# A stick-breaking attention loop: masks, value products and buffers rearranged on one core

**Profile.** How to read it: one execution, slowest core, us unless ns; L and a number is a source line. 1 busy time by engine, 2 the same in 40 slices (tenths; PEclk the granted TensorE clock), 3 DMA queues, 4 the chain that set the end, 5 groups by cost and what they waited for, 6 DMA issues and landing times.

```text
span 2627.5 us, 46136 instructions
## 1 busy us (share of the span) xinstructions
PE 2441.3 (93%) x19281; PEld 2308.1 (88%) x19281; DVE 1402.6 (53%) x1698; ACT 780.8 (30%) x834; POOL 462.8 (18%) x351
## 2 busy tenths in 40 slices
PE   6999999977989999999999999979889788999997
PEld 6999999864669999999999999768687767999997
DVE  4443444777825442445433446686777777443444
ACT  3222223134422221223222224342324323222221
POOL 2000012853202000012000011140503255000003
PEclk9999999977999999999999999989889898999998
DMA  3323326552412323223333323232222312223321
GB/s 115 96 82 95 95 72 183 171 166 75 143 58 66 95 80 112 80 76 108 88 88 101 83 80 103 65 100 65 89 77 73 91 59 82 81 84 109 83 79 63
DMA packets 409468, 243.97 MB, mean 93 GB/s; under 512 B 11346, under 2 KB 386458, under 8 KB 409296
## 3 DMA queue, kind: packets, MB, share of 16 engines
q1 hardware_dynamic: 408887, 242.05, 32.3%
q10 hardware_dynamic: 460, 0.20, 0.0%
HBM read 228.29 MB, written 14.58 MB: 92 GB/s over the span
## 4 chain that ended last, share of the span: by engine, by line
PE 79%; DVE 12%; POOL 4%; ACT 2%; issue 2%; DMA 1%; SPq 0%; ACTq 0%; DVEq 0%; POOLq 0%
PE PS L242 68%; POOL prod L802 3%; DVE xcs L1958 2%; PE PS L1012 2%; DVE cbuf L1190 1%; PE PS L895 1%; PE PS L1760 1%; DVE wl L219 1%; PE PS L974 1%; PE PS L1631 1%; PE PS L956 1%; PE PS L1723 1%; DVE dec L2085 1%; PE PS L1663 1%; PE PS L905 1%
## 5 line engine op out<-in xcount | busy, mean ns | idle before, releaser
L242 PE MATMUL PS<-hh,wh 128*128 128x260 f32 x3792 | 778.4, 287 | 23.9 <-DVE hl L284 12.4
L242 PE MATMUL PS<-hh,wl 128*128 128x260 f32 x3792 | 770.6, 285 | 0.0
L242 PE MATMUL PS<-hl,wh 128*128 128x260 f32 x3792 | 769.4, 285 | 0.0
L242 PEld LDWEIGHTS PS<-hh,wh 128*128 128x128 f32 x3792 | 592.4, 191 | 43.6 <-issue 37.8
L242 PEld LDWEIGHTS PS<-hh,wl 128*128 128x128 f32 x3792 | 590.7, 190 | 0.2
L242 PEld LDWEIGHTS PS<-hl,wh 128*128 128x128 f32 x3792 | 590.1, 190 | 0.2
L219 DVE TENSOR_TENSOR wl<-raw,wh 128x2048 fp32r<-128x2048 f32 (+2 forms) x195 | 445.8, 2286 | 175.1 <-ACT wh L215 175.0
L215 ACT ACTIVATE wh<-raw 128x2048 fp32r<-128x2048 f32 (+2 forms) x195 | 354.6, 1818 | 347.0 <-PE PS L242 311.7
L275 POOL TENSOR_TENSOR sqr<-xT 128x520 f32 (+1 forms) x48 | 52.6, 1095 | 1538.5 <-DVE xT L610 1410.1
L242 PE MATMUL PS<-hid_l,wh 128*128 128x260 f32 x1408 | 283.5, 283 | 0.0
L242 PE MATMUL PS<-hid_h,wl 128*128 128x260 f32 x1408 | 283.3, 282 | 0.0
(11 more groups left out here) (272 smaller groups left out, 2580.3 us busy)
## 6 DMA issues: line engine op xcount, KB each, us to landing
raw<-in_ffn_gate_dram SPq DMA_DIRECT2D x88, 512.0 KB, 4.0
raw<-in_ffn_up_dram SPq DMA_DIRECT2D x88, 512.0 KB, 5.2
raw<-in_ffn_down_dram SPq DMA_DIRECT2D x64, 384.0 KB, 4.0
raw<-in_ffn_down_dram SPq DMA_DIRECT2D x64, 320.0 KB, 3.6
raw<-in_m_in_proj_dram SPq DMA_DIRECT2D x40, 512.0 KB, 5.3
page<-in_cache_sb_v_dram SPq DMA_DIRECT2D x48, 256.0 KB, 2.7
raw<-in_ab_in_proj_dram SPq DMA_DIRECT2D x20, 512.0 KB, 5.2
ms_b<-in_state_ssm_dram SPq DMA_DIRECT2D x32, 256.0 KB, 3.0
```

The costliest lines, as they stand in the source:

```text
L242: ins = pe.matmul(out, x[:, k0, c:c + m], y[:, k, half * H2:(half + 1) * H2], start=k == 0 and a == 0, stop=k == nk - 1 and a == 2)
```

**Starting point.**

| | before |
|---|---|
| time, median of 3 runs | 2624.96 us |
| profiled execution, own time | 2629.21 us |
| its span | 2627.5 us |
| TensorE busy | 2441.3 us (93%) |
| VectorE busy | 1402.6 us (53%) |
| ScalarE busy | 780.8 us (30%) |
| GpSimd busy | 462.8 us (18%) |
| granted TensorE clock, mean | 0.957 |
| head loop, from the first scores pass on ScalarE to the last value product | 572.6 to 769.75 us |

**Reference program.**

```python
def sb_block(q, k, v, q_pos, k_pos, bias):
    z = jnp.einsum('bqhd,bkhd->bhqk', q.astype(F32), k.astype(F32)) * (SB_HEAD_DIM ** -0.5)
    z = z + bias.astype(F32)[None, :, None, None]
    mask = k_pos[None, :] < q_pos[:, None]
    lb = jnp.where(mask, jax.nn.log_sigmoid(-z), 0.0)
    rev = lax.cumsum(lb, axis=3, reverse=True)
    after = jnp.concatenate([rev[..., 1:], jnp.zeros_like(rev[..., :1])], axis=-1)
    wgt = jnp.where(mask, jnp.exp(jax.nn.log_sigmoid(z) + after), 0.0)
    return jnp.einsum('bhqk,bkhd->bqhd', wgt, v.astype(F32)).astype(v.dtype)

def conv_attn_mixer(h, conv_prev, k_past, v_past, q_offset, w_in, conv_w, conv_b, ln_g, ln_b, sb_bias, w_out):
    ...
    u = glu_a * jax.nn.sigmoid(glu_g)
    c, conv_new = causal_dwconv(u, conv_prev, conv_w, conv_b)
    ...
    a_out = jax.nn.silu(cn).astype(h.dtype)
    ...
    o = sb_attention(q, k_all, v_all, q_offset, sb_bias).reshape(b, t, hd)
    mixed = jnp.concatenate([a_out, o], axis=-1)
    return mixed @ w_out, conv_new, k, v
```

**Change tried.** The mask of the diagonal blocks, 0 or -1e30, is added to the scores in PSUM by a product with the identity matrix; VectorE's multiplications by 0 or 1 go. `zc` has two buffers. The value products of three samples (three, three, two) are issued in turn, head by head, each sample to its own output partition; the pages come in another order and none is left for the last iteration. The twelve convolution steps of an iteration are in three runs of four, with the maximum and the subtraction between them. `row_out` is called ahead of the other ScalarE work of an iteration. `tri`, `qmask` and `qrow` lie in other buffers.

```diff
@@ -646,12 +646,13 @@
                 vtok = sb_in(st, "vtok", [P, NTT, HD])
-                zc = sb_in(st, "zc", [P, W])
+                zc2 = sb_in(st, "zc", [P, 2, W])
+                zc = zc2[:, 0, :]
                 sp_ = sb_in(st, "spl", [P, NSP, W])
...
                 qb = sb_in(st, "qb", [P, 2, HD])
-                qrow = sb_in(st, "qrow", [B, HD])
+                qrow = sqr[0:B, 0:HD]
                 vbuf = sb_in(st, "vbuf", [P, 2, NT])
@@ -661,8 +662,11 @@
                 ptab = sb_in(st, "ptab", [1, B * NPG], I32)
-                tri = sb_in(st, "tri", [P, P])
-                qmask = sb_in(st, "qmask", [P, P])
+                tri = sdev[:, 0:P]
+                qmask = kT[:, 0, 0:P]
+                maskA = sb_in(st, "maskA", [P, P], F32R)
+                identA = sb_in(st, "identA", [P, P], F32R)
+                FAR = -1.0e30
                 flat = lambda a: a.rearrange("p k c -> p (k c)")
@@ -684,8 +688,8 @@
                          "qrow_in qb_mm qb_cp key_in0 key_in1 v_tr v_cp misc_tr misc_cp row_cp kv_out "
-                         "val0 val1 val2 val3 val4 val5 val6 val7 prod_done prod_free z_mm abs_done e_done lnp_done z_cp sp_max "
-                         "sp_done sum_mm t_done w_exp w_mask pv_mm pv_hi pv_lo dec dpv_mm "
+                         "val0 val1 val2 val3 val4 val5 val6 val7 prod_done prod_free z_mm abs_done e_done lnp_done z_cp "
+                         "sp_done sum_mm t_done w_exp pv_mm pv_hi pv_lo dec dpv_mm "
                          "orow_cp orow_in os_step mix_lo").split()
@@ -701,8 +705,17 @@
                 NR = 9
-                VROUNDS = [0] * 3 * NR + ([1] * (NR - 1) + [2]) * 6 + [1, 1, 0, 0, 0, 0, 0, 1, 1]
-                assert sum(VROUNDS) == B * NPG and len(VROUNDS) == NR * (NH + 2)
+                VGROUPS = [(0, 1, 2), (3, 4, 5), (6, 7)]
+                VUNITS = [[(b, pg) for b in grp] for grp in VGROUPS for pg in range(NPG)]
+                VPAGES = [bp for unit in VUNITS for bp in unit]
+                VROUNDS = [0] * 3 * NR + [0, 0, 1, 0, 1, 0, 1, 0, 1] * 6 + [0] * NR
+                assert sum(VROUNDS) == len(VUNITS) and len(VROUNDS) == NR * (NH + 2)
+
+                def pages_before(unit):
+                    return sum(len(x) for x in VUNITS[:unit])
+
+                def rows_end(b):
+                    return max(v for v, bp in enumerate(VPAGES) if bp[0] == b) + 1
 
@@ -766,11 +779,11 @@
                     sp.wait_ge(S["kv_out"], 80)
-                    for i in range(B * NPG):
+                    for i, (b, pg) in enumerate(VPAGES):
                         if i >= NV:
                             sp.wait_ge(S["dpv_mm"], i - NV + 1)
-                        load_page("cache_sb_v", i, vplace[i % NV], val_in[i % NV])
-                        if i == vstart(5) + NV:
+                        load_page("cache_sb_v", b * NPG + pg, vplace[i % NV], val_in[i % NV])
+                        if i == pages_before(vstart(5)) + NV:
                             load_static(sp, N0 + KS + 3)
@@ -783,13 +796,14 @@
                     pool.wait_ge(w_used, N0 + 2)
+                    pool.wait_ge(norm_rs, 2)
                     pool.memset(tri[:, :], 1.0).then_inc(S["masks"], 1)
-                    pool.memset(qmask[:, :], 1.0).then_inc(S["masks"], 1)
+                    pool.memset(qmask[:, :], 0.0).then_inc(S["masks"], 1)
                     pool.memset(uA[:, :, 0:PADW], 0.0).then_inc(S["masks"], 1)
...
                                        pattern=[[-1, P]], channel_multiplier=1).then_inc(S["masks"], 1)
-                    pool.affine_select(out=qmask[:, :], in_=qmask[:, :], compare_op=ALU.is_ge, fill=0.0, base=-1,
+                    pool.affine_select(out=qmask[:, :], in_=qmask[:, :], compare_op=ALU.is_ge, fill=FAR, base=-1,
                                        pattern=[[1, P]], channel_multiplier=-1).then_inc(S["masks"], 1)
@@ -885,26 +899,34 @@
                             pe.wait_ge(S["dec"], 8)
-                        for v in range(vstart(i, part), vstart(i, part + 1)):
-                            b, pg = divmod(v, NPG)
-                            q = 32 * (b % 3)
-                            pe.wait_ge(val_in[v % NV], 16 * (v // NV + 1))
-                            if pg == 0 and b >= 3:
-                                pe.wait_ge(S["orow_cp"], b - 2)
+                        for unit in range(vstart(i, part), vstart(i, part + 1)):
+                            v0 = pages_before(unit)
+                            for a, (b, pg) in enumerate(VUNITS[unit]):
+                                v = v0 + a
+                                pe.wait_ge(val_in[v % NV], 16 * (v // NV + 1))
+                                if pg == 0 and b >= 3:
+                                    pe.wait_ge(S["orow_cp"], b - 2)
                             for h in range(NH):
-                                ins = pe.matmul(PS[q:q + 1, 7, h * DH:(h + 1) * DH], dz[:, b, pg, h:h + 1],
-                                                vplace[v % NV][:, h * DH:(h + 1) * DH], start=pg == 0 and h == 0,
-                                                stop=pg == NPG - 1 and h == NH - 1)
-                            ins.then_inc(S["dpv_mm"], 1)
+                                for a, (b, pg) in enumerate(VUNITS[unit]):
+                                    v = v0 + a
+                                    q = 32 * (b % 3)
+                                    ins = pe.matmul(PS[q:q + 1, 7, h * DH:(h + 1) * DH], dz[:, b, pg, h:h + 1],
+                                                    vplace[v % NV][:, h * DH:(h + 1) * DH], start=pg == 0 and h == 0,
+                                                    stop=pg == NPG - 1 and h == NH - 1)
+                                    if h == NH - 1:
+                                        ins.then_inc(S["dpv_mm"], 1)
 
...
                         r = DH * (h % 2)
-                        for kb in range(NTT):
-                            ins = pe.matmul(z_ps[:, KO[kb]:KO[kb] + KW[kb]],
-                                            kT[r:r + DH, h // 2, kb * P:(kb + 1) * P],
-                                            qT[r:r + DH, h // 2, kb * P:T], start=True, stop=True)
+                        for kb in (0, 1, 3, 2):
+                            pe.matmul(z_ps[:, KO[kb]:KO[kb] + KW[kb]],
+                                      kT[r:r + DH, h // 2, kb * P:(kb + 1) * P],
+                                      qT[r:r + DH, h // 2, kb * P:T], start=kb != 3, stop=False)
+                        for kb in (0, 1, 3, 2):
+                            ins = pe.matmul(z_ps[:, KO[kb]:KO[kb] + P], identA[:, :], maskA[:, :], start=False,
+                                            stop=kb != 1)
                         ins.then_inc(S["z_mm"], 1)
@@ -936,10 +958,10 @@
                     pe.wait_ge(S["u1_free"], KS)
+                    pe.wait_ge(S["masks"], 7)
                     scores(0)
...
                     v_tokens(3)
-                    pe.wait_ge(S["masks"], 5)
                     pe.wait_ge(S["qb_cp"], B)
@@ -947,7 +969,7 @@
                             r = DH * (h % 2)
-                            pe.wait_ge(S["w_mask"], h + 1)
+                            pe.wait_ge(S["w_exp"], h + 1)
                             if h == 0:
@@ -1091,7 +1113,7 @@
 
-                        act.wait_ge(S["dpv_mm"], (b + 1) * NPG)
+                        act.wait_ge(S["dpv_mm"], rows_end(b))
                         q = 32 * (b % 3)
@@ -1109,11 +1131,15 @@
                             tap(5)
-                            act.wait_ge(S["t_done"], h)
-                        act.activation(zc[:, :], z_ps, ACT.Identity, scale=SCALE, bias=biasb[:, h:h + 1])\
+                        if h >= 2:
+                            act.wait_ge(S["t_done"], h - 1)
+                        act.activation(zc2[:, h % 2, :], z_ps, ACT.Identity, scale=SCALE, bias=biasb[:, h:h + 1])\
                             .then_inc(S["z_cp"], 1)
...
                     for i in range(NH + 2):
+                        for b in range(B):
+                            if pages_before(vstart(i - 1)) < rows_end(b) <= pages_before(vstart(i)):
+                                row_out(b)
                         if i == 3:
@@ -1148,16 +1174,15 @@
                             hi_static(act, N0 + KS + 1)
-                        for b in range(B):
-                            if vstart(i - 1) < (b + 1) * NPG <= vstart(i):
-                                row_out(b)
                         if i == NH:
...
                                 act.activation(lnsq(k), cbuf[:, k, :], ACT.Square).then_inc(S["ln_sq"], 1)
-                    row_out(B - 1)
+                    for b in range(B):
+                        if rows_end(b) > pages_before(vstart(NH + 1)):
+                            row_out(b)
                     act.wait_ge(S["os_step"], 1)
@@ -1235,14 +1260,6 @@
 
-                    def diagonal(a):
-
```

(31 more changed lines are left out.)

**Predicted.** ScalarE's ring was to rule five heads, 19.5 us against 21.7, 12 us together, the last three gaining more. Between 25 to 28 us with overlapping value products and about 10 without, it took 18 us less: 2607 us, range 2593 to 2619.

**Outcome.** About level: a run takes 0.3% less time than it did.

The changed kernel takes 2618.21 us, median of 12 executions (2605.35 to 2623.70); the kernel before 2624.77 us, also of 12 (2619.44 to 2637.53). The ratio is 0.997, 95% interval 0.9957 to 0.9983: 6.6 us, a quarter of one per cent. It was to be 18 us; the 2618.21 us lie just inside the range of 2593 to 2619, at its slow end.

What follows compares the result with a forecast made beforehand.

Steps and rivals of the forecast that it cites:

- The old series of subtraction, copy, maximum and masks: In the eight attention heads, one buffer put copy, maximum and masking in series after the subtraction, 5.8 us before TensorE.
- The masks cost VectorE 11.4 us, and mask products on TensorE 0.25 us a head: Head loop: four VectorE operations, 1.43 us a head, go; four short mask matmuls, estimated 0.25 us a head, come in.
- A ring of 19.5 us a head on ScalarE: Between two subtractions: passes, taps, copy, maximum, four convolution steps, subtraction, exponential; 19.5 us against 21.7, 12 us over five heads.
- Whether products of different samples overlap: TensorE's interleaved value products in the head loop: the prediction leaned to a part of the overlap, 18 us less.
- If they overlap, TensorE falls below the ring and the loop ends 25 to 28 us earlier: Head loop, overlap case: TensorE needs less time a head than ScalarE's 19.5 us cycle; loop ends 25 to 28 us earlier.
- If they do not overlap, the gain is about 10 us: Head loop, no overlap: TensorE needs about 21 us a head in the last six iterations; gain about 10 us.
- The end part: End of the attention loop: value products no longer stand among the last statistics; most of the no-overlap case's 10 us.
- The slower rival: Head loop: taps before copy, convolution steps 1.65 us each, 23.5 us a head, TensorE idle, lower clock: 2637 us; slower, 0.04.
- None of it hidden later: After the attention loop: the output projection waits for this chain, so all 18 us should remain in the kernel time.

**Why the prediction missed.**

The direction was right; the forecast of 2607 us lies 11 us below the measured 2618.21, because much of what the rest of the change gains is given back inside the head loop. The main cause is the interleaving, the value products of three samples issued in turn. They run three at a time, so TensorE finishes each group early, waits for the next pages (13.1 us in four places), and drops from 2.4 to 1.2 GHz; the scores of the next head stand behind those pages in its order and then take 4.56 us instead of 2.4, and ScalarE waits 12.1 us for them in heads 5 to 7. With the interleaving alone undone the kernel took 2609.12 us, 9.1 less than with it, and was 15.6 us faster than the kernel before.

- **The old series of subtraction, copy, maximum and masks is broken up.** Right, but its worth up to the seventh subtraction was nil: 731.7 us after, 729.4 before. The first subtraction came 11 us later, since the maximum of the next head now stands before it; the next three intervals were 12.6 us shorter, and the fifth and sixth lost 4.6 us.
- **The masks cost VectorE 11.4 us, and mask products on TensorE 0.25 us a head.** The first size was right (11.6 us in the profile of before), the second too small: the four products take 0.59 us a head at full clock and 1.04 at the lower. The worth was not there: VectorE then waits 61.3 us for score copies, so its freed time was mostly not on the path. With the masks back on VectorE the kernel took 2620.95 us, 2.7 more, which is not resolved.
- **A ring of 19.5 us a head on ScalarE** (its passes, taps and score copy, then VectorE's maximum, four steps and subtraction, then the exponential). Right where nothing else stood in it: the intervals to the second and fourth subtraction are 19.7 and 19.4 us. The third, 21.8, holds a wait of 2.5 us for the samples' sums; the fifth holds 3.7 us of weight split and row copies, which the prediction left out, and takes 23.3 us even without the interleaving. Its gain of 2.2 us over five heads is 11 us, not 12. The maximum took 1.96 us on average, not 1.50. With the score copy moved ahead of the taps the kernel took 2607.45 us, and the fifth subtraction came 10 us earlier.
- **Whether products of different samples overlap.** They do in full: 48 in 1.08 us against 16 in 0.98. The prediction put weight on a part. The Trainium skill, "TensorEngine Tiling (Array Packing)", section "Key Properties", says that different tiles can work in parallel; the trace agrees with its 48 in 1.08 us.
- **If they overlap, TensorE falls below the ring and the loop ends 25 to 28 us earlier.** This is the step that failed. It counted TensorE's freed time and not what feeds it: eight page buffers, each refilled only when its page is used, which are emptied three at a time. The square root behind the loop came 15.3 us earlier in the profile. The intervals to the fifth and sixth subtraction took 24.9 and 23.5 us instead of the ring's 19.5, and ScalarE's waits for late scores are 2.6 and 5.7 us of them. With the scores moved ahead of the waiting group the kernel took 2610.65 us; with useless matmuls in the idle places, 2610.18 us. Each removes most or all of ScalarE's wait for scores in heads 5 to 7, and each comes out some 8 us faster.
- **If they do not overlap, the gain is about 10 us.** Issued sample after sample, with all the rest of the change, the gain is 15.6 us (2609.12 against 2624.76 of the kernel before, timed beside it), but its interval reaches from 9 to 22 us, so 10 is not excluded. The heads were put at 21 us each on TensorE; the last two intervals took 15.3 and 14.8. The prediction had the order of its two cases reversed: more overlap was to give more, and gave less.
- **The end part.** It is shorter, as named: 13.6 us from the last subtraction to the square root instead of 22.4, since no value products stand among the statistics. The places of the products changed alone, in the kernel before, gave 15.6 us there and 2622.91 against 2625.84 us in time, a difference that is not resolved.
- **The slower rival** named TensorE idle at a lower clock. That came, in heads 5 to 7, though by pages and not by the ring. Its other half, convolution steps of 1.65 us in the ring, did not come in the changed kernel (four took 3.10 us); with the copy ahead of the taps it did (6.79 us).
- **None of it hidden later.** Not quite: of 15.3 us at the square root 13.7 are left at the next feed-forward part and 11.7 at the end of the profiled span. The medians differ by 6.6 us; the profile of before is 4.4 us above its median.

Of TensorE's clock the Trainium skill, "TensorE: Matmul & The Clock Gate", Part 1, says that the slow state is the default and activity lifts it. The trace agrees: 0.84 and 0.70 granted from 670 to 690 and 690 to 712 us with the interleaving, 1.00 and 1.00 without, and TensorE was busy for 35.2 of the 42 us with it, 40.1 without.

What stays open: how the 15.6 us without interleaving split among second buffer, runs of four convolution steps, mask products and places of the value products. The second buffer and the order of VectorE's steps were not tried alone, nor were more page buffers with the interleaving kept. How page wait and clock share the 8 us is estimated and not measured: each run that took one away also took away some of the other or of its effect. The 9.1 us itself is a difference of medians of 12 and 7 executions that overlap (2605.35 to 2623.70 and 2606.53 to 2618.20 us); that three separate ways of removing the wait give 8 to 9 us each is what supports it.

**What to carry to other kernels.**

When a change makes an engine's filler work (the value products that fill its idle places here) three times as fast, ask at once what refills its buffers, and what critical work stands behind it in the same queue: filler that can stall belongs behind the critical work. A busy TensorE at 2.4 GHz can beat a relieved one that idles and restarts at 1.2 GHz, so freed time is a gain only if the next thing is there to run. Count a relief of an engine only in the stretches where that engine ends last.

**What the runs showed of the hardware.**

- Value products with one output row each, written to rows 0, 32 and 64 of one PSUM bank in turn: 48 of 64 columns in 1.08 us, 22 ns each; 16 of one row in 0.98 us, 61 ns each. Page after page inside a group, 48 took 2.33 to 2.40 us, or 49 to 50 ns each, which is less than three times 0.98.
- After a page wait of 2.6 us on TensorE (to 665.67 us of after) the scores behind it ran at half clock and took 4.56 us; without the interleaving, after a page wait of 1.8 us, they took 2.35 us.
- VectorE's maximum over 1,280 columns took 1.49 us in the changed kernel where GpSimd rested at its start, and 2.06 to 2.32 us where it started during one of GpSimd's additions.
- Four of VectorE's convolution steps (512 columns) took 3.10 us alone and, with the copy ahead of the taps, 6.79 us beside GpSimd's additions; these took 1.76 us each there (8.78 us for five), 1.34 on average in the changed kernel.
